# A decoder trunk on one core: weight slots moved to six different starts past a multiple of 256 bytes, and the small tiles allocated last

## The edit

A row of the slots of `Wh` and `Wl` grows from 1056 floats (4,224 bytes) to 1096 (4,384 bytes, 17 x 256 + 32), so that the six slots begin at 0, 32, 64, 96, 128 and 160 bytes past a multiple of 256. The added floats are never touched; two views cut them off. `Wl` follows six longer rows and so starts 192 bytes further on, modulo 256. Eleven small tiles are allocated after all others and no longer lie in front of `diag`, `QK` and the rest, so the addresses of nearly all later tiles move too. No instruction is added, removed or reordered.

```diff
+SLOT_ROW = 1096
...
-        Wh = sb("Wh", [P, SLOTS, KT * WITH_GATES], F32R)
-        Wl = sb("Wl", [P, SLOTS, KT * WITH_GATES], F32R)
+        Wh = sb("Wh", [P, SLOTS, SLOT_ROW], F32R)
+        Wl = sb("Wl", [P, SLOTS, SLOT_ROW], F32R)
         gate_raw = sb("gate_raw", [P, DEPTH, KT, GATES])
         aH = sb("aH", [P, 2, SEQ], F32R)
         aL = sb("aL", [P, 2, SEQ], F32R)
         gact = sb("gact", [P, 2, SEQ])
         hid = sb("hid", [P, 2, SEQ])
-        stat = sb("stat", [P, HALVES, 8])
-        bias = sb("bias", [P, 1])
-        prm_rows = sb("prm_rows", [R_END, DEPTH, P])
-        prm_all = sb("prm_all", [P, DEPTH, R_END])
-        prm = sb("prm", [P, R_END])
-        nrm_all = sb("nrm_all", [P, 3, DEPTH, KT])
-        dt_all = sb("dt_all", [P, DEPTH, DN_HEADS])
-        al_all = sb("al_all", [P, DEPTH, DN_HEADS])
-        pos_i = sb("pos_i", [P, HALVES], I32)
-        pos_f = sb("pos_f", [P, HALVES])
-        trig = sb("trig", [P, 2, HALVES, ATT_DIM])
-        sind, cosd = trig[:, 0, :, :], trig[:, 1, :, :]
         diag = sb("diag", [P, HALVES, P])
...
         ga = sb("ga", [P, 20, 16])
+        stat = sb("stat", [P, HALVES, 8])
+        bias = sb("bias", [P, 1])
...
+        trig = sb("trig", [P, 2, HALVES, ATT_DIM])
+        sind, cosd = trig[:, 0, :, :], trig[:, 1, :, :]
...
-            return t[:, a:b + 1:b - a, :].rearrange("p s (k c) -> p s k c", k=KT)
+            return t[:, a:b + 1:b - a, 0:KT * WITH_GATES].rearrange("p s (k c) -> p s k c", k=KT)
...
-                return t[:, MIX_SLOTS[i], :].rearrange("p (k c) -> p k c", k=KT)[:, :, 0:P]
+                return t[:, MIX_SLOTS[i], 0:KT * WITH_GATES].rearrange("p (k c) -> p k c", k=KT)[:, :, 0:P]
```

More of the change, by code:

```diff
@@ L256, in build @@
         ga = sb("ga", [P, 20, 16])
+        stat = sb("stat", [P, HALVES, 8])
+        bias = sb("bias", [P, 1])
+        prm_rows = sb("prm_rows", [R_END, DEPTH, P])
+        prm_all = sb("prm_all", [P, DEPTH, R_END])
+        prm = sb("prm", [P, R_END])
+        nrm_all = sb("nrm_all", [P, 3, DEPTH, KT])
+        dt_all = sb("dt_all", [P, DEPTH, DN_HEADS])
+        al_all = sb("al_all", [P, DEPTH, DN_HEADS])
+        pos_i = sb("pos_i", [P, HALVES], I32)
+        pos_f = sb("pos_f", [P, HALVES])
+        trig = sb("trig", [P, 2, HALVES, ATT_DIM])
+        sind, cosd = trig[:, 0, :, :], trig[:, 1, :, :]
         nrm_first = hid[0:DEPTH * KT, 1, 0:P]
```

## What the kernel has to compute

```python
D_MODEL, SEQ, DEPTH, D_FF = 1024, 256, 2, 2816

def swiglu(h, w_gate, w_up, w_down):
    return (jax.nn.silu(h @ w_gate) * (h @ w_up)) @ w_down

for l in range(DEPTH):
    h = rms_norm(x, ffn1_norm[l])
    x = x + 0.5 * swiglu(h, ffn1_w_gate[l], ffn1_w_up[l], ffn1_w_down[l])
    h = rms_norm(x, mix_norm[l])
    proj = h @ w_in[l]                       # 1024 x 3080
    ...                                      # attention, pooling, gated delta rule
    x = x + jnp.concatenate([ya, yb, yc], axis=-1) @ w_out[l]
    h = rms_norm(x, ffn2_norm[l])
    x = x + 0.5 * swiglu(h, ffn2_w_gate[l], ffn2_w_up[l], ffn2_w_down[l])
return rms_norm(x, final_norm)
```

## Where the time went without the edit

| | before |
|---|---|
| time, median of 3 runs | 1031.2 us (1030.87 to 1031.75) |
| the profiled execution: span | 1029.2 us |
| TensorE matmuls busy | 1018.1 us (99%) |
| TensorE weight loads busy (beside the matmuls) | 887.9 us (86%) |
| VectorE / ScalarE / GpSimd busy | 738.5 / 603.0 / 210.0 us |
| chain of waits | TensorE 95%, VectorE 2%, ScalarE 2% |
| granted TensorE clock, mean | 0.998 |
| mean DMA rate | 172 GB/s |

### Its profile

How to read it: one execution, slowest core, us unless ns; L and a number is a source line. 1 busy time by engine, 2 the same in 40 slices (tenths; PEclk the granted TensorE clock), 3 DMA queues, 4 the chain that set the end, 5 groups by cost and what they waited for, 6 DMA issues and landing times.

```text
span 1029.2 us, 19004 instructions
## 1 busy us (share of the span) xinstructions
PE 1018.1 (99%) x6482; PEld 887.9 (86%) x6482; DVE 738.5 (72%) x1204; ACT 603.0 (59%) x1101; POOL 210.0 (20%) x248
## 2 busy tenths in 40 slices
PE   9999999999999999999999999999999999999996
PEld 7888888899988888888888888889999888888885
DVE  6677666798776866666777666678986877666665
ACT  6555555776655655555675555558675575555554
POOL 2867111100400211111111111110014003111111
PEclk9999999999999999999999999999999999999999
DMA  7966666584124666666747666665732238666661
GB/s 246 281 201 188 185 192 190 138 247 153 63 63 123 192 197 187 193 190 184 205 136 211 184 184 188 192 171 164 226 103 66 88 95 266 185 189 196 184 184 41
DMA packets 249881, 176.79 MB, mean 172 GB/s; under 512 B 5875, under 2 KB 235400, under 8 KB 249704
## 3 DMA queue, kind: packets, MB, share of 16 engines
q1 hardware_dynamic: 248800, 174.35, 57.2%
q0 software_dynamic: 400, 1.43, 0.4%
q10 hardware_dynamic: 632, 0.34, 0.1%
HBM read 175.05 MB, written 1.05 MB: 171 GB/s over the span
## 4 chain that ended last, share of the span: by engine, by line
PE 95%; DVE 2%; ACT 2%; issue 0%; DVEq 0%; POOL 0%; POOLq 0%; ACTq 0%
PE bank L742 30%; PE bank L745 16%; PE bank L726 13%; PE bank L727 13%; PE bank L728 13%; PE bank L786 1%; PE bank L1138 1%; PE bank L1125 1%; PE bank L1061 1%; PE bank L751 1%; ACT big L1455 1%; DVE X L1894 1%; PE bank L793 1%; ACT X L1462 1%; DVE Wl L1852 0%; ACT L1567 0%
## 5 line engine op out<-in xcount | busy, mean ns | idle before, releaser
L1852 DVE TENSOR_TENSOR Wl<-raw,Wh 128x1024 fp32r<-128x1024 f32 x324 | 413.8, 1285 | 77.7 <-ACT Wh L1391 77.6
L1391 ACT ACTIVATE Wh<-raw 128x1024 fp32r<-128x1024 f32 x323 | 330.5, 1054 | 84.1 <-PE bank L728 82.2
L742 PE MATMUL bank<-X,Wh 128*128 128x512 f32 x1344 | 336.8, 393 | 0.0
L742 PEld LDWEIGHTS bank<-X,Wh 128*128 128x128 f32 x1344 | 246.8, 188 | 48.9
L745 PEld LDWEIGHTS bank<-X,Wl 128*128 128x128 f32 x1344 | 182.9, 189 | 14.3 <-DVE Wl L1852 0.3
L609 POOL TENSOR_TENSOR gact<-gact,pooled 128x256 f32<-128x256 f32 x85 | 73.8, 868 | 575.7 <-DVE gact L1951 567.1
L745 PE MATMUL bank<-X,Wl 128*128 128x256 f32 x1344 | 187.2, 282 | 0.0
L726 PE MATMUL bank<-Wh,aH 128*128 128x512 f32 x336 | 132.9, 395 | 0.0
L727 PE MATMUL bank<-Wl,aH 128*128 128x512 f32 x336 | 131.9, 392 | 0.0
L728 PE MATMUL bank<-Wh,aL 128*128 128x512 f32 x336 | 131.5, 391 | 0.0
L1506 ACT ACTIVATE dec<-bank 128x256 f32<-128x256 f32 x88 | 33.6, 382 | 118.6 <-PE bank L745 118.5
(11 more groups left out here) (319 smaller groups left out, 1291.7 us busy)
## 6 DMA issues: line engine op xcount, KB each, us to landing
raw<-in_ffn_w_gate SPq DMA_DIRECT2D x88, 512.0 KB, 3.8
raw<-in_ffn_w_up SPq DMA_DIRECT2D x88, 512.0 KB, 3.7
raw<-in_ffn_w_down SPq DMA_DIRECT2D x88, 512.0 KB, 4.3
raw<-in_w_in SPq DMA_DIRECT2D x48, 512.0 KB, 4.3
raw<-in_w_out SPq DMA_DIRECT2D x16, 512.0 KB, 3.5
cst<-in_consts POOLq DMA_DIRECT2D x1, 1200.0 KB, 6.2
xr<-in_x SPq DMA_DIRECT2D x2, 512.0 KB, 4.2
out_x<-big SPq DMA_DIRECT2D x3, 256.0 KB, 2.7
```

The lines of the kernel that those rows point to most:

```text
L742: nc.tensor.matmul(b[:, :], piece(Wh, s)[:, k, :], X[:, k, :, :], start=k == 0, stop=False)
L1391: return nc.scalar.activation(Wh[:, s, 0:D_MODEL], raw[:, s, :], ACT.Copy).then_inc(hi_cast.sem, 1)
L1852: return nc.vector.tensor_tensor(Wl[:, s, 0:D_MODEL], raw[:, s, :], Wh[:, s, 0:D_MODEL].bitcast(F32), ALU.subtract).then_inc(lo_cast.sem, 1)
```

## Timing with the edit

Run time stayed within half a per cent, up by 0.17%.

The change makes the kernel slower by a little under 0.2%: 1033.2 us in the median of 20 runs (1032.34 to 1033.75) against 1031.38 us for the kernel before in the same session, ratio 1.0017 with a 95% interval of 1.0011 to 1.0024. The profiled execution takes 1031.7 us, granted clock 0.998 as before.

A forecast was written before the change was run, and what follows sets the result against it. TensorE, busy 1018.1 of 1029.2 us, was taken to bound the kernel. Half of the 1.8 to 3 us gain expected if only offsets from 128 on lose gave 1029.8 us, 8 times in 10 between 1025 and 1036.

The forecast's parts named there:

- TensorE sets the end and the change can act only through its pace: Whole kernel: TensorE busy 1018.1 of 1029.2 us, 95% of the chain of waits; moved addresses act only through its operand reads.
- The pace depends on the slot: FFN stages: slots 1, 3 and 5, at 128 bytes, cost 0.11 us per two tiles, 4.8 us over 44 pairs.
- The loss belongs to the slot's own offset: Weight slots: if offsets from 128 on lose, 4 and 5 keep it, 1 and 3 lose it; 1.8 to 3 us go.
- The rest of the tiles move, which is worth little: Other tiles move to even offsets; worth little, as the mixer's small matmuls are a small part of the time.
- Half of a possible gain of 1.8 to 3 us comes, 1029.8 us: Whole kernel: half the gain of the case where loss starts at 128; almost nothing if cost grows smoothly from 0.
- The strongest way to the other side: Only offset 0 good, or starts 32 past 64-multiples cost more: five of six slots lose, some 1034.5 us; slower 0.28.

## Looking back

### Why the prediction was wrong

The main cause: TensorE's 512-column float32r matmuls run in even steps of 227 ns when their stationary and their moving operand start at the same number of bytes past a multiple of 256, and in uneven steps of about 232 ns when they do not; the change took such equality away from slots that had it. With X, all weight slots and the activations at 0 the kernel took 1028.28 us (before 1031.5); with all of them at 128 it took 1029.03 us (before 1031.09), with the same group times to 1 ns; with the weights at 0 and X alone at 128 the wide groups took 1857 or 1858 ns in place of 1813 and 1841, and the kernel 1032.29 us.

What the change did with that. Before, the wide matmuls of slots 0 and 4 had their weights at 0 as X has (1813 and 1829 ns against 1858 and 1860 for slots 1 and 3), and the down product of slot 2 had weights at 0 as aH and aL had (2748 ns against 2781 for slot 5). After, only slot 0 still matches X, and no slot of the down product matches aH, which moved to 128 while slots 2 and 5 have 64 and 160 in `Wh`, 0 and 96 in `Wl`. Wide groups lost 53 ns per pair of tiles and down groups 39; the low matmuls of 256 columns won 34. That is 58 ns, some 2.4 us over 42 pairs; the four SwiGLU stages were 2.3 us longer in the trace, the two mixers 0.6 us shorter together, and the time rose by 1.8 us (ratio 1.0017, 1.0011 to 1.0024).

Point by point:

- *TensorE sets the end and the change can act only through its pace.* Right. Its busy time rose by 2.7 us, 1.8 of them from the first weight matmul on, and no other engine's by as much as 1 us.
- *The pace depends on the slot: 1.98 or 2.02 us for eight wide matmuls, 2.74 or 2.78 us for a down piece, 4.8 us between no slot losing and as before.* The reading was right, and with every slot at 0 the direction held; the size was 3.2 us, since the up groups still pay some five uneven matmuls on their way into the even step (1841 ns, where 1813 is the time in step); the down groups reached the 2748 ns of the quicker slot.
- *The loss belongs to the slot's own offset, perhaps from 128 on, so that slots 1 and 3 get quick at 32 and 96 and slots 4 and 5 keep a loss.* This is the step that failed: the loss does not belong to the slot's offset but to its difference from the other operand's. After the change the wide groups of slots 1 and 3 took 1864 and 1860 ns, no less than before (1858 and 1860), and slot 4, which had little loss to keep (1829 ns before), took 1856. The trace before showed weights at 0 and 128 but X and aH only at 0, so "offset 128" and "another offset than its partner" could not be told apart in it, and the prediction took the first without asking where the second operand starts. With the slots left as they were and aH, aL and the rest moved to 128, slot 5's down product, still at 128, fell from 2781 to 2720 ns, and slot 2's rose from 2748 to 2774.
- *The rest of the tiles move, which is worth little.* Wrong for aH and aL. They are the down product's stationary operand, and whether a down group is even hangs on their start as much as on the slot's.
- *Half of a possible gain of 1.8 to 3 us comes, 1029.8 us.* Wrong in direction, by way of the failed step. That 1033.2 us lies between the stated 1025 and 1036 is owed to the width that was left for the other side, not to the mechanism.
- *The strongest way to the other side: offset 0 alone is good, five of six slots lose, 1034.5 us.* This came closest in effect: with X at 0, only weights at 0 could match it. It overstated the time, because it did not see that the low matmuls get shorter with the move of `Wl` (43 ns per pair of tiles with the slots of `Wl` alone staggered). With the stagger of `Wh` alone, where most of that gain is missing and even slot 0's group (1852 ns) no longer finds the even step, the kernel took 1036.57 us.

That TensorE's pace did not hang on sharing an offset with the slots that ScalarE and VectorE write is shown too: with all slots at one offset both engines cast into slots of the same offset while TensorE read, and a pair of tiles took 16,613 ns, the least of all the runs (the same with that offset at 128). The Trainium skill, on the page "SBUF — State Buffer", section "Who interferes with whom", gives TensorE two read ports of its own, one for the moving operand and one for weight loads, and calls them independent. For other engines this run shows nothing against it; between the two operands of TensorE itself, 1858 ns with X at 128 against 1813 with X at 0 show that the pace depends on both addresses together, and there the measurement decides, though no run shows whether the ports are where it comes about.

What stays open: why equal offsets bring the even step (no run looked inside the engine); how finely the offsets have to agree, since all offsets tried were multiples of 32 bytes, and the equal ones 0 or 128; why some groups take up to five matmuls to find the step and one never did; and why a mixer became 0.29 us shorter, which none of the parts alone showed in full.

### What to carry to other kernels

In a kernel bound by TensorE whose matmuls reload weights each time, look at the distance between the starts of single matmuls by buffer: if it alternates with the buffer, compare the addresses of both operands, not of one. Give the stationary and the moving operand of long float32r matmuls the same start modulo 256 bytes, which here means a slot row that is a multiple of 256 and no odd tile in front; rows padded to 1088 floats won 0.27%, where the change with 1096 lost 0.17%. Before an address change is costed, list every operand that it moves, since moving one side of a pair can undo what the other side had.

### What the runs showed of the hardware

- In the even step a 512-column float32r matmul with a new weight load takes 227 ns and a 256-column one 120 ns (from start to start). The difference, 107 ns for 256 columns, is 2.4 columns per ns, at the granted clock of 1.00 in these stretches, 2.4 GHz; so both pay the same 13 to 14 ns on top of their columns.
- With unequal offsets the two lengths go opposite ways: 512 columns take about 232 ns in the mean, 256 columns often less than 120 (a group of eight takes 933 to 948 ns in twelve of the eighteen groups with unequal offsets in the eight traces, 954 to 962 in the other six, against 951 to 953 in 13 of the 14 with equal offsets; the fourteenth, slot 4 with only the slots of `Wh` staggered, took 938).
- The step repeats to the nanosecond over 40 tiles and four stages although DMA traffic and both casting engines run beside it, and a group of 512 columns in step can hand it on to the next one of 512 columns: each wide group with equal offsets that came right after a down group in step was in step at once. After low groups it took up to five matmuls, even where the low group was in its own even step.
